# Gate-and-up part of a SwiGLU layer: every step block by block

## The chip, the cores and the metric

The kernel runs on one core of a Trainium2 chip. The time is that of the whole program on the device, in microseconds (us). A core has a matmul engine (TensorE, PE in the rows; PEld is its loading of weights), and VectorE (DVE), ScalarE (ACT) and GpSimd (POOL) for everything elementwise; SyncE (SP) issues the DMA transfers. Each engine works through its own instructions in order, and semaphores order the engines against each other.

## What is computed

Two layers of a streaming encoder, for 1024 prompt frames and 8 streams of 16 frames, so 1152 columns in all. Each layer has a mixer (attention and a short convolution, then a state-space mixer) and a SwiGLU feed-forward part. The change is in the first half of the latter:

```python
D_MODEL = 1024
D_FF = -(-8 * D_MODEL // (3 * 256)) * 256      # 2816

def swiglu(h, w_gate, w_up, w_down):
    return (jax.nn.silu(h @ w_gate) * (h @ w_up)) @ w_down

xp = xp + rmsnorm(swiglu(rmsnorm(xp, g[2]), *fw), g[3])
```

## The kernel before

All matmuls take f32 operands split into two f16 halves, a high part and the rest, and sum three products: high times high, low times high, high times low (`multiply`, L149 to L151). Activations are kept split in `x_hi` and `x_lo`. Weights arrive in f32 in `w_raw`, two slots; `split_hi` (L122, ACT) writes `w_hi`, and `split_lo` (L133, DVE) then writes `w_lo`, also two slots each. Unit u of the weights uses slot u % 2. SP loads unit u into its slot once unit u-2 is split (`load_weights`).

`stage_gate_up` computes silu(gate) times up for 2816 rows in 22 steps of 128 (`FT`), step i with one weight unit of the gate (slot s, j = 0) and one of the up matrix (j = 1), 128 x 1024 each. The 1152 columns are cut in three blocks of 384 (`BLOCKS`, `BW`). A product is one half j of one block b: 8 tiles of K with three matmuls each, 24 in all, into PSUM bank 3j+b (`f_gu` in the rows).

Behind a gate product: `scale` on DVE (bank times the norm factor `acc`, into `gate`, L1578), `silu` on ACT (L1543), a multiplication by `acc` on Pool (L1615). Behind an up product: `combine` on DVE (bank times gate, into `mid`, L1585), `high` on ACT (cast to f16 in `mid_hi`, L1547), and on Pool the rest in `mid_lo` (L1619, called the low part below). Pool runs all three multiplications of a step and then all three low parts, in both kernels. `gate` and `mid` have three slots, one a block.

`each_step` writes out steps 0 and 1 (`LEADING`) and step 21, and runs steps 2 to 20 in a loop. In the leading steps PE goes block by block, gate then up of each. Step 0 also holds the norm and residual of the stage before (`Start`). In the loop and in step 21 PE goes half by half, three gate products and then three up products. DVE runs in each step: three scales, w_lo of the next gate unit, three combines, w_lo of the next up unit. ACT runs likewise: three silus, w_hi, three highs, w_hi. A split waits until PE has made the last product that reads its slot: product 5 and product 6 of a leading step, product 3 and product 6 of another one (`split_next`, `split_u`). Before a step's products PE waits for both halves of its unit (`weights_split`).

The down projection follows in the same block (`stage_project_y`). Its units are 128 x 1408, and each of its products of one unit and one block has 33 matmuls. Its first unit is split in step 21.

Of the kernel before, what the change touches and what calls it, by code (L numbers as in the profile page):

```python
# [1468 lines left out]
def stage_gate_up(c, block, tag, s, mid_hi, mid_lo, post, pre, x_in, x_out, early):  # L1469
# [3 lines left out]
    with ExitStack() as ctx:  # L1473
# [11 lines left out]
        LEADING = 2  # L1485

        def acc_at(i, leading, j, b):

            return (2 * b + j if leading else 3 * j + b) + 1 + 6 * i

        def split_next(eng, split, j, i, leading, last):
            if leading:
                split(eng, s + 2 * i + j + 2, 0, acc_ready, 6 * i + 5 + j)
            else:
                split_u(c, eng, split, s, s + j, i, last, acc_ready)

        def each_step(engine, body):
            for i in range(LEADING):
                body(i, True, False)
            with engine.Fori(LEADING, FT - 1) as i:  # L1500
                body(i, False, False)
            body(FT - 1, False, True)
# [6 lines left out]
        @block.tensor  # L1509
        def _(pe):  # L1510
            def product(i, j, b, hook=None):
                if not (isinstance(i, int) and i == 0):
                    pe.wait_ge((scaled, mid_ready)[j], b - 2 + 3 * i)
                c.multiply(bank[3 * j + b][:, 0:BW], s + j, KD, c.x_hi, c.x_lo, 0, blk(b), True, True, hook
                           ).then_inc(acc_ready, 1)

            def first_step(b, j, hook):
                c.weights_split(pe, s + j)
                product(0, j, b, hook)

            def body(i, leading, last):
                if leading and i == 0:
                    lead.tensor(pe, first_step)
                elif leading:
                    for b in range(BLOCKS):
                        for j in range(2):
                            c.weights_split(pe, s + j, i)
                            product(i, j, b)
                else:
                    for j in range(2):  # L1530
                        c.weights_split(pe, s + j, i)
                        for b in range(BLOCKS):
                            product(i, j, b)

            each_step(pe, body)

        @block.scalar
        def _(act):
# [10 lines left out]
            def body(i, leading, last):  # L1549
                if leading and i == 0:  # L1550
                    split_next(act, c.split_hi, 0, 0, True, False)
                    lead.root(act, 2)
                    split_next(act, c.split_hi, 1, 0, True, False)
                    for b in range(BLOCKS):
                        silu(0, b)
                    for b in range(BLOCKS):
                        high(0, b)
                    return
                for b in range(BLOCKS):
                    silu(i, b)  # L1560
                split_next(act, c.split_hi, 0, i, leading, last)
                for b in range(BLOCKS):
                    high(i, b)
                split_next(act, c.split_hi, 1, i, leading, last)
# [4 lines left out]
        def _(dve):  # L1569
            lead.vector(dve)  # L1570

            def scale(i, leading, b):
                dve.wait_ge(acc_ready, acc_at(i, leading, 0, b))
                if leading:
# [5 lines left out]
            def combine(i, leading, b):  # L1580
                dve.wait_ge(acc_ready, acc_at(i, leading, 1, b))
# [5 lines left out]
            def body(i, leading, last):  # L1587
                if leading and i == 0:
                    scale(0, True, 0)
                    split_next(dve, c.split_lo, 0, 0, True, False)  # L1590
                    lead.factor(dve, 1)
                    scale(0, True, 1)
                    split_next(dve, c.split_lo, 1, 0, True, False)
# [7 lines left out]
                split_next(dve, c.split_lo, 0, i, leading, last)  # L1601
                for b in range(BLOCKS):
                    combine(i, leading, b)
                split_next(dve, c.split_lo, 1, i, leading, last)
# [1197 lines left out]
```

## Time and profile before

| | us |
|---|---|
| median of 3 runs | 3149.67 |
| lowest, highest | 3146.08, 3149.97 |
| the profiled execution | 3150.18 |
| its span, first to last instruction | 3148.4 |
| PE busy (matmuls) | 2974.7 (94%) |
| DVE, ACT, POOL busy | 1371.5, 917.1, 803.7 |

The mean granted clock of TensorE over the span is 0.969 of full speed (2.4 GHz). The two gate-and-up parts lie at 502 to 1033 us and 2313 to 2864 us of the span. A timeline row gives the start of an instruction, its length, engine, line, output and inputs, and in brackets the engine's idle time before it with what ended it; a row that ends in x3 holds three like instructions. The ends of matmuls are modelled, so the distance of their starts is what counts. Buffer numbers are left out of names: `f_gu` is any of the eight banks.

### The profile page before, as it was taken

The numbers are of one execution on the slowest core, as the hardware profiler recorded it, in microseconds if no ns is written. First come the engines' busy times: TensorE is split into PE (matmuls) and PEld (weight loads), VectorE is DVE, ScalarE is ACT, GpSimd is POOL, SyncE is SP. The second block draws the span as 40 slices with busy tenths as digits, with TensorE's granted clock in tenths as the row PEclk, the third lists the DMA queues.
The fourth block names the chain that finished last, engine by engine and source line by source line (L and its number), as shares of the span: only waits on it lengthen the run. The fifth ranks groups of instructions, "written<-read, shape, count | busy, mean of one in ns | idle before, by whom it ended". The sixth has DMA issues, their size and how long they took to land. (4 is left out here: it accounts for less than half of the span.)

```text
span 3148.4 us, 46408 instructions
## 1 busy us (share of the span) xinstructions
PE 2974.7 (94%) x17702; PEld 1778.1 (56%) x17702; DVE 1371.5 (44%) x2163; ACT 917.1 (29%) x1736; POOL 803.7 (26%) x783
## 2 busy tenths in 40 slices
PE   5899897999999999688999999999879999999997
PEld 3565554666666666454555555555445666666664
DVE  4355427222222111568758658659673222221113
ACT  4233234222222111334424424424342222221111
POOL 3010104222222000425515415416332222221002
PEclk8999998999999999788999999999989999999998
DMA  3200313111111111311120120120141111111113
GB/s 115 51 28 21 35 56 132 43 44 47 47 40 52 46 46 38 137 51 44 48 74 31 55 69 30 54 74 24 58 136 52 42 45 47 47 40 55 46 66 100
DMA packets 78970, 178.33 MB, mean 57 GB/s; under 512 B 15216, under 2 KB 43504, under 8 KB 78704
## 3 DMA queue, kind: packets, MB, share of 16 engines
q1 hardware_dynamic: 78832, 176.50, 17.6%
q8 instruction: 86, 1.41, 0.2%
q14 instruction: 52, 0.43, 0.1%
HBM read 147.53 MB, written 28.94 MB: 56 GB/s over the span
## 5 line engine op out<-in xcount | busy, mean ns | idle before, releaser
L149 PE MATMUL f_gu<-x_hi,w_hi 128*128 128x384 f16 x2112 | 692.2, 328 | 16.1 <-DVE x_lo L623 11.2
L150 PE MATMUL f_gu<-x_lo,w_hi 128*128 128x384 f16 x2112 | 692.2, 328 | 0.0
L151 PE MATMUL f_gu<-x_hi,w_lo 128*128 128x384 f16 x2112 | 692.1, 328 | 0.0
L133 DVE SCALAR_TENSOR_TENSOR w_lo<-w_raw,w_hi 128x1024 f16<-128x1024 f32 (+1 forms) x151 | 200.0, 1324 | 391.6 <-ACT w_hi L122 391.6
L151 PE MATMUL f_dn<-f_mid_hi,w_lo 128*128 128x384 f16 x1056 | 344.2, 326 | 0.0
L150 PE MATMUL f_dn<-f_mid_lo,w_hi 128*128 128x384 f16 x1056 | 344.2, 326 | 0.0
L149 PE MATMUL f_dn<-f_mid_hi,w_hi 128*128 128x384 f16 x1056 | 344.2, 326 | 0.0
L149 PEld LDWEIGHTS f_gu<-x_hi,w_hi 128*128 128x128 f16 x2112 | 207.5, 98 | 161.3 <-DVE x_lo L623 13.5
L150 PEld LDWEIGHTS f_gu<-x_lo,w_hi 128*128 128x128 f16 x2112 | 207.4, 98 | 139.4 <-issue 6.4
L151 PEld LDWEIGHTS f_gu<-x_hi,w_lo 128*128 128x128 f16 x2112 | 207.7, 98 | 138.5 <-issue 3.2
L1615 POOL TENSOR_TENSOR f_gu_gate<-f_gu_gate,acc 128x384 f32<-128x384 f32 x132 | 131.5, 997 | 384.4 <-ACT f_gu_gate L1543 384.4
L122 ACT ACTIVATE w_hi<-w_raw 128x1024 f16<-128x1024 f32 (+1 forms) x151 | 167.9, 1114 | 210.4 <-PE f_dn L151 194.1
L1619 POOL TENSOR_TENSOR f_mid_lo<-f_gu_mid,f_mid_hi 128x384 f32 x132 | 120.1, 912 | 373.0 <-ACT f_mid_hi L1547 373.0
L1578 DVE TENSOR_TENSOR f_gu_gate<-f_gu,acc 128x384 f32<-128x384 f32 x132 | 73.6, 557 | 307.6 <-PE f_gu L151 307.2
L1585 DVE TENSOR_TENSOR f_gu_mid<-f_gu,f_gu_gate 128x384 f32<-128x384 f32 x132 | 73.0, 557 | 296.8 <-PE f_gu L151 295.2
L1543 ACT ACTIVATE f_gu_gate<-f_gu_gate 128x384 f32<-128x384 f32 x132 | 68.8, 523 | 390.0 <-DVE f_gu_gate L1578 390.0
L1547 ACT CAST f_mid_hi<-f_gu_mid 128x384 f32 (+1 forms) x132 | 67.3, 512 | 382.3 <-DVE f_gu_mid L1585 382.3
L491 POOL TENSOR_TENSOR y<-y,f_dn_tail_xr 128x384 f32<-128x384 f32 x16 | 17.1, 1083 | 492.7 <-DVE y L394 492.7
L149 PEld LDWEIGHTS f_dn<-f_mid_hi,w_hi 128*128 128x128 f16 x1056 | 103.7, 98 | 67.8
L151 PEld LDWEIGHTS f_dn<-f_mid_hi,w_lo 128*128 128x128 f16 x1056 | 103.3, 98 | 68.3
L150 PEld LDWEIGHTS f_dn<-f_mid_lo,w_hi 128*128 128x128 f16 x1056 | 103.3, 98 | 67.8
L150 PE MATMUL ss_seg<-x_lo,w_hi 128*128 128x384 f16 x384 | 126.4, 329 | 0.0
(367 smaller groups left out, 5528.4 us busy)
## 6 DMA issues: line engine op xcount, KB each, us to landing
w_raw<-in_gate_up SPq DMA_DIRECT2D x88, 512.0 KB, 3.5
w_raw<-in_ssm_w SPq DMA_DIRECT2D x56, 512.0 KB, 3.6
w_raw<-in_down SPq DMA_DIRECT2D x32, 704.0 KB, 4.1
mid_x<-y SPq DMA_DIRECT2D x18, 768.0 KB, 4.3
w_raw<-in_ab_w_in SPq DMA_DIRECT2D x18, 512.0 KB, 3.5
ss_state<-in_state SPq DMA_DIRECT2D x32, 256.0 KB, 3.5
out_new_state<-ss_state SPq DMA_DIRECT2D x32, 256.0 KB, 2.2
f_dn_tail_xr<-mid_x SPq DMA_DIRECT2D x8, 768.0 KB, 5.3
```

Of the source, the lines that this page charges most:

```text
L122: self.nc.scalar.activation(self.w_hi[:, u % 2, 0:cols], self.w_raw[:, u % 2, 0:cols], AF.Copy, scale=WSCALE).then_inc(self.w_hi_ready, 1)
L133: self.nc.vector.scalar_tensor_tensor(self.w_lo[:, u % 2, 0:cols], self.w_raw[:, u % 2, 0:cols], WSCALE, self.w_hi[:, u % 2, 0:cols], ALU. ...
L149: self.nc.tensor.matmul(out, wh, xh, start=(first and k == 0), stop=False)
L150: self.nc.tensor.matmul(out, wh, xl, start=False, stop=False)
L151: mm = self.nc.tensor.matmul(out, wl, xh, start=False, stop=(last and k == k_tiles - 1))
L491: c.nc.gpsimd.tensor_tensor(y, y, self.xr[:, n % self.slots, j], ALU.add).then_inc(self.x_pool, 1)
L1543: nc.scalar.activation(gate[:, b, :], gate[:, b, :], AF.Silu).then_inc(sil_ready, 1)
L1547: nc.scalar.copy(mid_hi[:, ds(i, 1), blk(b)], mid[:, b, :].unsqueeze(1)).then_inc(hi_ready, 1)
L1578: nc.vector.tensor_tensor(gate[:, b, :], bank[b][:, 0:BW], c.acc[:, blk(b)], ALU.mult).then_inc(scaled, 1)
L1585: nc.vector.tensor_tensor(mid[:, b, :], bank[3 + b][:, 0:BW], gate[:, b, :], ALU.mult).then_inc(mid_ready, 1)
L1615: nc.gpsimd.tensor_tensor(gate[:, b, :], gate[:, b, :], c.acc[:, blk(b)], ALU.mult).then_inc(gate_ready, 1)
L1619: nc.gpsimd.tensor_tensor(mid_lo[:, ds(i, 1), blk(b)], mid[:, b, :].unsqueeze(1), mid_hi[:, ds(i, 1), blk(b)], ALU.subtract).then_inc(lo_r ...
```

## The change

All steps now go block by block on PE. The second step and the last one use the same code as the loop. The gate split waits for product 5 and the up split for product 6 in every step. On DVE the combine of a block now comes behind the scale of the next block, and on ACT the high of a block behind the silu of the next one; the split of the gate unit stands between high 1 and high 2 (on DVE between combine 1 and combine 2). Step 0, Pool and SP are as they were. Number of instructions and their sizes do not change.

```diff
--- before.py
+++ after.py
@@ -1482,22 +1482,20 @@
                      (1, 3, 5))
         acc_ready, scaled, sil_ready, gate_ready, mid_ready, hi_ready, lo_ready = (
             c.sem(f"{tag}_{x}") for x in ("acc", "scaled", "sil", "gate", "mid", "hi", "lo"))
-        LEADING = 2
-
-        def acc_at(i, leading, j, b):
-
-            return (2 * b + j if leading else 3 * j + b) + 1 + 6 * i
-
-        def split_next(eng, split, j, i, leading, last):
-            if leading:
-                split(eng, s + 2 * i + j + 2, 0, acc_ready, 6 * i + 5 + j)
+        def acc_at(i, j, b):
+
+            return 2 * b + j + 1 + 6 * i
+
+        def split_next(eng, split, j, i, last):
+            if last:
+                split(eng, s + j + 2 + 2 * i, 0, acc_ready, 5 + j + 6 * i)
             else:
-                split_u(c, eng, split, s, s + j, i, last, acc_ready)
+                split(eng, s + j + 2, i, acc_ready, 5 + j + 6 * i)
 
         def each_step(engine, body):
-            for i in range(LEADING):
-                body(i, True, False)
-            with engine.Fori(LEADING, FT - 1) as i:
+            body(0, True, False)
+            body(1, False, False)
+            with engine.Fori(2, FT - 1) as i:
                 body(i, False, False)
             body(FT - 1, False, True)
 
@@ -1518,19 +1516,14 @@
                 c.weights_split(pe, s + j)
                 product(0, j, b, hook)
 
-            def body(i, leading, last):
-                if leading and i == 0:
+            def body(i, first, last):
+                if first:
                     lead.tensor(pe, first_step)
-                elif leading:
-                    for b in range(BLOCKS):
-                        for j in range(2):
-                            c.weights_split(pe, s + j, i)
-                            product(i, j, b)
-                else:
+                    return
+                for b in range(BLOCKS):
                     for j in range(2):
                         c.weights_split(pe, s + j, i)
-                        for b in range(BLOCKS):
-                            product(i, j, b)
+                        product(i, j, b)
 
             each_step(pe, body)
 
@@ -1548,9 +1541,9 @@
 
             def body(i, leading, last):
                 if leading and i == 0:
-                    split_next(act, c.split_hi, 0, 0, True, False)
+                    split_next(act, c.split_hi, 0, 0, False)
                     lead.root(act, 2)
-                    split_next(act, c.split_hi, 1, 0, True, False)
+                    split_next(act, c.split_hi, 1, 0, False)
                     for b in range(BLOCKS):
                         silu(0, b)
                     for b in range(BLOCKS):
@@ -1558,10 +1551,11 @@
                     return
                 for b in range(BLOCKS):
                     silu(i, b)
-                split_next(act, c.split_hi, 0, i, leading, last)
-                for b in range(BLOCKS):
-                    high(i, b)
-                split_next(act, c.split_hi, 1, i, leading, last)
+                    if b:
+                        high(i, b - 1)
+                split_next(act, c.split_hi, 0, i, last)
+                high(i, 2)
+                split_next(act, c.split_hi, 1, i, last)
 
             each_step(act, body)
 
@@ -1570,15 +1564,15 @@
             lead.vector(dve)
 
             def scale(i, leading, b):
-                dve.wait_ge(acc_ready, acc_at(i, leading, 0, b))
-                if leading:
+                dve.wait_ge(acc_ready, acc_at(i, 0, b))
+                if leading is True:
                     dve.wait_ge(lead.factor_ready, b + 1)
                 if not (isinstance(i, int) and i == 0):
                     dve.wait_ge(mid_ready, b - 2 + 3 * i)
                 nc.vector.tensor_tensor(gate[:, b, :], bank[b][:, 0:BW], c.acc[:, blk(b)], ALU.mult).then_inc(scaled, 1)
 
             def combine(i, leading, b):
-                dve.wait_ge(acc_ready, acc_at(i, leading, 1, b))
+                dve.wait_ge(acc_ready, acc_at(i, 1, b))
                 dve.wait_ge(gate_ready, b + 1 + 3 * i)
                 if not (isinstance(i, int) and i == 0):
                     dve.wait_ge(lo_ready, b - 2 + 3 * i)
@@ -1587,10 +1581,10 @@
             def body(i, leading, last):
                 if leading and i == 0:
                     scale(0, True, 0)
-                    split_next(dve, c.split_lo, 0, 0, True, False)
+                    split_next(dve, c.split_lo, 0, 0, False)
                     lead.factor(dve, 1)
                     scale(0, True, 1)
-                    split_next(dve, c.split_lo, 1, 0, True, False)
+                    split_next(dve, c.split_lo, 1, 0, False)
                     lead.factor(dve, 2)
                     scale(0, True, 2)
                     for b in range(BLOCKS):
@@ -1598,10 +1592,11 @@
                     return
                 for b in range(BLOCKS):
                     scale(i, leading, b)
-                split_next(dve, c.split_lo, 0, i, leading, last)
-                for b in range(BLOCKS):
-                    combine(i, leading, b)
-                split_next(dve, c.split_lo, 1, i, leading, last)
+                    if b:
+                        combine(i, leading, b - 1)
+                split_next(dve, c.split_lo, 0, i, last)
+                combine(i, leading, 2)
+                split_next(dve, c.split_lo, 1, i, last)
 
             each_step(dve, body)
```

PE inside the loop, where the first product of a step ends and the second begins (`f0_gu0` and `f0_gu1` are the gate banks of blocks 0 and 1, `f0_gu3` the up bank of block 0). Before:

```order
L149 MATMUL f0_gu0<-x_hi,w_hi 128x384
L150 MATMUL f0_gu0<-x_lo,w_hi 128x384
L151 MATMUL f0_gu0<-x_hi,w_lo 128x384
L1513 REGISTER_ALU
L149 MATMUL f0_gu1<-x_hi,w_hi 128x384
```

After:

```order
L149 MATMUL f0_gu0<-x_hi,w_hi 128x384
L150 MATMUL f0_gu0<-x_lo,w_hi 128x384
L151 MATMUL f0_gu0<-x_hi,w_lo 128x384
L138 REGISTER_ALU
L149 MATMUL f0_gu3<-x_hi,w_hi 128x384
```

The second product is now the up product of block 0, with the wait for its weights (L138) ahead of it.

DVE in step 1, which is written out and has the order that the loop has, without its register instructions (`f0_gu0` to `f0_gu2` are gate banks, `f0_gu3` to `f0_gu5` up banks). Before:

```order
L1578 TENSOR_TENSOR f0_gu_gate<-f0_gu0,acc 128x384
L1578 TENSOR_TENSOR f0_gu_gate<-f0_gu1,acc 128x384
L1578 TENSOR_TENSOR f0_gu_gate<-f0_gu2,acc 128x384
L133 SCALAR_TENSOR_TENSOR w_lo<-w_raw,w_hi 128x1024
L1585 TENSOR_TENSOR f0_gu_mid<-f0_gu3,f0_gu_gate 128x384
L1585 TENSOR_TENSOR f0_gu_mid<-f0_gu4,f0_gu_gate 128x384
L1585 TENSOR_TENSOR f0_gu_mid<-f0_gu5,f0_gu_gate 128x384
L133 SCALAR_TENSOR_TENSOR w_lo<-w_raw,w_hi 128x1024
```

After:

```order
L1572 TENSOR_TENSOR f0_gu_gate<-f0_gu0,acc 128x384
L1572 TENSOR_TENSOR f0_gu_gate<-f0_gu1,acc 128x384
L1579 TENSOR_TENSOR f0_gu_mid<-f0_gu3,f0_gu_gate 128x384
L1572 TENSOR_TENSOR f0_gu_gate<-f0_gu2,acc 128x384
L1579 TENSOR_TENSOR f0_gu_mid<-f0_gu4,f0_gu_gate 128x384
L133 SCALAR_TENSOR_TENSOR w_lo<-w_raw,w_hi 128x1024
L1579 TENSOR_TENSOR f0_gu_mid<-f0_gu5,f0_gu_gate 128x384
L133 SCALAR_TENSOR_TENSOR w_lo<-w_raw,w_hi 128x1024
```

Two of the three combines moved ahead of the gate unit's w_lo, the second of them between the last scale and that w_lo.

ACT in the same step. Before:

```order
L1543 ACTIVATE f0_gu_gate<-f0_gu_gate 128x384 x3
L122 ACTIVATE w_hi<-w_raw 128x1024
L1547 CAST f0_mid_hi<-f0_gu_mid 128x384 x3
L122 ACTIVATE w_hi<-w_raw 128x1024
L1500 UNCONDITIONAL_BRANCH
```

After:

```order
L1536 ACTIVATE f0_gu_gate<-f0_gu_gate 128x384 x2
L1540 CAST f0_mid_hi<-f0_gu_mid 128x384
L1536 ACTIVATE f0_gu_gate<-f0_gu_gate 128x384
L1540 CAST f0_mid_hi<-f0_gu_mid 128x384
L122 ACTIVATE w_hi<-w_raw 128x1024
L1540 CAST f0_mid_hi<-f0_gu_mid 128x384
L122 ACTIVATE w_hi<-w_raw 128x1024
```

A cast now stands between the last silu and the gate unit's w_hi, and the two w_hi are one cast apart instead of three.

## Rows read from the trace of the kernel before

**Rows 1.** Stages by windows: time, then busy us (and count) per engine, granted clock, DMA

```profile
560.00:1010.00 450.00, 450.00 (x2771) 270.96 (x2770) 113.38 (x156) 97.54 (x156) 111.39 (x117) 1.00 0.14 46
```

**Rows 2.** The page: groups with busy us, mean ns, idle before; DMA issues with landing

```profile
L149 PE MATMUL f_gu<-x_hi,w_hi 128*128 128x384 f16 x2112 | 692.2, 328 | 16.1 <-DVE x_lo L623 11.2
...
L1619 POOL TENSOR_TENSOR f_mid_lo<-f_gu_mid,f_mid_hi 128x384 f32 x132 | 120.1, 912 | 373.0 <-ACT f_mid_hi L1547 373.0
...
w_raw<-in_gate_up SPq DMA_DIRECT2D x88, 512.0 KB, 3.5
```

**Rows 3.** Timeline of PE: start us, length us, instruction; product 6, step 1; step 2

```profile
561.42 0.33 PE L149 MATMUL f_gu<-x_hi,w_hi 128*128 128x384 f16 x1
...
565.32 0.33 PE L149 MATMUL f_gu<-x_hi,w_hi 128*128 128x384 f16 x1
```

**Rows 4.** Timeline of ACT: end of step 1, then the gate split of the last step

```profile
562.22 0.52 ACT L1543 ACTIVATE f_gu_gate<-f_gu_gate 128x384 f32<-128x384 f32 x1 [7.28 <-DVE f_gu_gate L1578]
...
562.64 1.04 ACT L122 ACTIVATE w_hi<-w_raw 128x1024 f16<-128x1024 f32 x1
...
1022.85 1.36 ACT L122 ACTIVATE w_hi<-w_raw 128x1408 f16<-128x1408 f32 x1
```

**Rows 5.** Timeline of DVE inside the loop, step 3

```profile
602.72 1.23 DVE L133 SCALAR_TENSOR_TENSOR w_lo<-w_raw,w_hi 128x1024 f16<-128x1024 f32 x1 [1.53 <-ACT w_hi L122]
...
604.68 0.56 DVE L1585 TENSOR_TENSOR f_gu_mid<-f_gu,f_gu_gate 128x384 f32<-128x384 f32 x1 [0.74 <-PE f_gu L151]
```

**Rows 6.** Timeline of DVE: end of steps 0 and 1, then the last step

```profile
543.45 1.01 DVE L1585 TENSOR_TENSOR f_gu_mid<-f_gu,f_gu_gate 128x384 f32<-128x384 f32 x2
...
561.62 0.56 DVE L1578 TENSOR_TENSOR f_gu_gate<-f_gu,acc 128x384 f32<-128x384 f32 x1 [7.24 <-PE f_gu L151]
...
563.79 1.23 DVE L133 SCALAR_TENSOR_TENSOR w_lo<-w_raw,w_hi 128x1024 f16<-128x1024 f32 x1 [1.60 <-ACT w_hi L122]
...
568.02 1.93 DVE L133 SCALAR_TENSOR_TENSOR w_lo<-w_raw,w_hi 128x1024 f16<-128x1024 f32 x1 [1.61 <-ACT w_hi L122]
...
1024.31 1.62 DVE L133 SCALAR_TENSOR_TENSOR w_lo<-w_raw,w_hi 128x1408 f16<-128x1408 f32 x1 [1.93 <-ACT w_hi L122]
```

**Rows 7.** Timeline of DVE: two weight splits outside this part

```profile
494.23 1.62 DVE L133 SCALAR_TENSOR_TENSOR w_lo<-w_raw,w_hi 128x1024 f16<-128x1024 f32 x1 [1.28 <-ACT w_hi L122]
...
1364.37 1.22 DVE L133 SCALAR_TENSOR_TENSOR w_lo<-w_raw,w_hi 128x1024 f16<-128x1024 f32 x1
```

**Rows 8.** Timeline of PE: the matmul that waited for the split at 1364.37

```profile
1365.69 0.48 PE L149 MATMUL ss_zt<-x_hi,w_hi 128*128 128x384 f16 x1 [5.04 <-DVE w_lo L133]
```

**Rows 9.** Timeline of ACT inside the loop, step 3

```profile
601.64 1.04 ACT L122 ACTIVATE w_hi<-w_raw 128x1024 f16<-128x1024 f32 x1
...
605.37 0.51 ACT L1547 CAST f_mid_hi<-f_gu_mid 128x384 f32 x1 [2.68 <-DVE f_gu_mid L1585]
```

**Rows 10.** Timeline of Pool: four adds in a row, then the end of step 1

```profile
493.77 5.46 POOL L491 TENSOR_TENSOR y<-y,ao_tail_xr 128x384 f32<-128x384 f32 x4
...
562.82 0.99 POOL L1615 TENSOR_TENSOR f_gu_gate<-f_gu_gate,acc 128x384 f32<-128x384 f32 x1 [6.80 <-ACT f_gu_gate L1543]
...
566.22 2.65 POOL L1619 TENSOR_TENSOR f_mid_lo<-f_gu_mid,f_mid_hi 128x384 f32 x3 [2.40 <-ACT f_mid_hi L1547]
```

**Rows 11.** Timeline of Pool inside the loop, beside the split at 602.72

```profile
601.82 0.99 POOL L1615 TENSOR_TENSOR f_gu_gate<-f_gu_gate,acc 128x384 f32<-128x384 f32 x1 [2.82 <-ACT f_gu_gate L1543]
```

**Rows 12.** Timeline of PE: three gaps and the matmuls behind them

```profile
544.15 0.32 PE L149 MATMUL f_gu<-x_hi,w_hi 128*128 128x384 f16 x1 [2.32 <-DVE f_gu_mid L1585]
...
545.15 0.53 PE L149 MATMUL f_gu<-x_hi,w_hi 128*128 128x384 f16 x1
...
548.35 0.40 PE L150 MATMUL f_gu<-x_lo,w_hi 128*128 128x384 f16 x1
...
1800.53 0.33 PE L149 MATMUL ss_zt<-x_hi,w_hi 128*128 128x384 f16 x1 [1.58 <-ACT ss_pad L2187]
...
2376.41 0.32 PE L149 MATMUL f_gu<-x_hi,w_hi 128*128 128x384 f16 x1 [2.33 <-DVE f_gu_mid L1585]
```

## The prediction

> **What bounds the kernel now.** I read the stages by windows first, then the page's costliest groups, then single instructions in order of time. The whole gate-and-up loop is TensorE (PE) alone: from 560 to 1010 us it is busy 450.00 of 450.00 us at a granted clock of 1.00 [rows 1]. The part's matmuls have 16.1 us of idle time in front of them over both layers, 11.2 of it for x_lo in step 0 [rows 2] and 2.32 and 2.33 for f_gu_mid, at the second product of step 1 [rows 12]. So in steps 2 to 21 the order of products has nothing to win on PE. What is to be read is slack: how long before PE needs it is each step's weight pair ready, before and after.
>
> The unit is one product: 24 matmuls, 8 tiles of K times hi*hi, lo*hi, hi*lo. They start 0.16 us apart, and one product takes 3.90 us (561.42 to 565.32) [rows 3]; a step of six takes 23.4 us. Before, in the loop the gate weights are last read by the third product of a step and needed again behind the sixth: three products, 11.7 us, for a renewal (w_hi on ACT, w_lo on DVE) of 1.04 + 1.23 us [rows 4, 5].
>
> **The change part by part.**
> *PE.* Same 144 matmuls a step, same data; only banks and weight halves alternate. Nothing by itself. But now gate weights are read by products 1, 3, 5 and needed behind product 6, up weights by 2, 4, 6 and needed behind 1. Each renewal has one product, 3.90 us, instead of three.
>
> *Is that enough?* The kernel before already does it once a layer, at the end of step 1, and the rows there are my ruler. Call S the start of the scale of block 2 behind the fifth product: S = 561.62, which is 0.20 us after product 6 began (561.42) [rows 3, 6]. Without a stall the next step's first matmul starts at S+3.70 (565.32). There: scale at S, silu at S+0.60, w_hi at S+1.02 to S+2.06, w_lo at S+2.17 to S+3.40 [rows 4, 6], and PE shows no gap [rows 3]. A w_lo that ends is followed by the matmul that waits 0.10 us later (1365.59 to 1365.69) [rows 7, 8]. So w_lo may end at S+3.60 at the latest; 0.20 us were to spare.
>
> *What the changed order adds to that chain.* DVE now runs scale 2, combine 1, w_lo, combine 2, w_lo; ACT runs silu 2, high 1, w_hi, high 2, w_hi. Combine 1 has had its product for one product's time, but stands behind scale 2: S+0.47 to S+1.03 (spacing of such a pair: 1.01 - 0.56 = 0.45 to 0.47 [rows 6], length 0.56 [rows 5]). High 1 waits for it; in the loop a cast starts 0.13 us after its combine ends (605.24 to 605.37) [rows 5, 9]: S+1.16. The next ACT instruction follows its predecessor by 0.42 us (562.22 to 562.64) [rows 4], so w_hi runs from S+1.58 to S+2.62, and w_lo is ready to start at S+2.66 (0.04 later, 602.68 to 602.72 [rows 5, 9]). Uncontended it ends at S+3.89: 0.29 us too late.
>
> *Pool.* Its code is the same, but what meets what is not. It does gate 2 at S+1.20 to S+2.19 (562.82) and then, since high 0 is now long done, the low part of block 0 at once, where before it waited for the casts. Its length is 0.91 [rows 2], and three in a row take 2.65 us, so 0.87 apart [rows 10]; behind the gate instruction I take S+2.16 to S+3.07. w_lo does not run beside it. At 568.02 a w_lo met the third low part (to 568.87) and took 1.93 instead of 1.23 us: it ended at 569.95, 1.08 us after the Pool instruction [rows 6, 10]. So the end is S+3.07+1.08 = S+4.15, the first matmul S+4.25, and the **stall 0.55 us** a step. This does not hang on the small terms of the ACT chain: any w_lo that asks between S+2.16 and S+3.07 ends there.
>
> The Trainium skill, page "SBUF — State Buffer", section "Who interferes with whom", says that DVE instructions with two SBUF inputs contend with a GpSimd instruction that reads SBUF, and that the one that issued first keeps the shared pair for its whole length while the other fully blocks. By that rule w_lo would need its full 1.23 us behind Pool, end at S+4.30, and each stall would be 0.70 us, 30 us in all by an estimate; the row at 568.02 shows 1.08, and the row decides.
>
> *The up weights.* Call L the end of the gate half's w_lo. PE restarts at L+0.10 and needs the up half one product later, so by L+3.90. Combine 2 L-0.09 to L+0.47, high 2 L+0.60, w_hi L+1.02 to L+2.06, w_lo L+2.10 to L+3.33; Pool's last low part is over at about L+2.2, and an overlap of 0.09 us cost nothing at 602.72 [rows 5, 11]. Ready 0.57 us early. No second stall; that margin is the cover, and it costs one for one if gone.
>
> *Weights from HBM.* Each raw half is still asked for as soon as its split is done, a step ahead of use: 3.5 us to land [rows 2] against about 19. The two loads of a step now start some 3.4 us apart instead of 12, and nothing waits for them.
>
> *First and last step.* Step 0 and the 2.32 us stall behind it are unchanged (combine 0 of step 0 comes late either way). The boundary into the down projection was covered by three products; now its splits are 1408 wide: w_hi 1.36, w_lo 1.62 us [rows 4, 6]. w_hi ends near S+2.96, w_lo is free to start near S+3.0, Pool just ending, and ends at S+4.62; first matmul S+4.72: 1.02 us. The second half of the down weights is needed only three products of 33 matmuls later.
>
> *Clock.* Idle PE can cost the clock: after the 2.32 us stall, matmuls start 0.32 us apart (the 1.2 GHz level) from 545.15 to 548.35, ten of them, 1.6 us lost [rows 12]. The same 2.33 us before 2376.41 brought no such stretch in the second layer, nor did a gap of 1.58 us before 1800.53: the matmuls behind them are shown 0.32 to 0.33 us long, the length at the 2.4 GHz level, against 0.53 in the slow stretch [rows 12]. Stalls of 0.55 us, 24 us apart, I take at nothing.
>
> **The sum.** Boundaries 1 to 2 up to 20 to 21 are 20 a layer: 20 x 0.55 = 11.0, with 1.02 for the down boundary 12.0, two layers 24.0 us. The profiled execution took 3150.18 us (span 3148.4), 0.5 over the median of 3149.67. So 3174.2 beside it, 3173.7 beside the median: 0.8% slower.
>
> **Rivals.**
> *No wait for Pool.* If w_lo runs beside Pool unhindered, the stall is 0.29 us: 2 x (20 x 0.29 + 1.02) = 13.6 us, 3163. The w_lo of 568.02 speaks against it.
> *Pool keeps its turn.* Low part 1 follows low part 0 directly; if it goes first, w_lo ends at S+3.94+1.08 = S+5.02, stall 1.42, in all near 60 us, 3210. Against it: at 494.23 a w_lo was asked for amid four Pool instructions in a row and took 1.62 us, so it got in between two of them [rows 7, 10].
> *Clock drop at each stall.* Up to 1.6 us more at 42 places: 24 + 67 = 91 us, 3241; a third of them, 3196. The 1.58 us gap speaks against it.
> *Hidden after all (not slower).* The mechanism is at the same boundary: w_lo done by S+3.60. It decides at 0.55 us of chain: if combine 1 and high 1 slipped in front of scale 2 and silu 2, and Pool's low part with them, the chain would be that of step 1 before, S+3.40, and the sum zero, 3149.7. For it: that boundary did hold, with 0.20 us to spare. Against it: the order of DVE and ACT is fixed in the code, scale 2 ahead of combine 1. There is no stall in steps 2 to 21 to gain from; the half-clock stretch of 1.6 us could go away, too little to count.
> *More than the sum.* If the 0.57 us margin of the up weights fails by some 0.2 us a step, 8 us more, which I count with the forecast.
>
> **How the numbers follow.** The forecast with its neighbours 0.1 to 0.2 us either side 0.66; no wait for Pool 0.12; Pool keeps its turn 0.07; clock 0.07; hidden 0.08. A measurement tells about 0.2%, 6.3 us, from no change; that is 0.15 us a boundary. Faster by more than that 0.02 and within it 0.06 come out of the hidden case, slower 0.92. The range runs from just under the case without the port wait, 3160, to the forecast with a clock drop at one boundary in three, 3196, which also holds stalls of up to 1.0 us; outside lie the hidden case and the far ends of Pool and clock.
>
> **What would show it.** In the loop, a PE idle time before the first matmul of a step, released by w_lo, about 20 a layer of 0.5 to 0.6 us and one near 1.0 at the down projection; steps 23.95 us apart; w_lo of the gate half stretched from 1.23 to about 1.5 us with Pool's low part 0 beside it, the up half 1.23. Low part 1 on Pool near 1.9 us. A step of 23.7 says no port wait, one of 24.8 says Pool twice, matmuls 0.32 us apart in the loop say clock. A w_lo that ends before S+3.60, or a wait on anything but w_lo, makes the account wrong.

## The result and the profile after

The changed kernel takes 3179.14 us (median of 4 runs, 3175.45 to 3180.61), the kernel before 3149.82 us beside it (4 runs, 3146.08 to 3153.53). The ratio is 1.0093, 95% interval 1.0081 to 1.0105: slower by 29.3 us, where 24.0 were forecast.

From the page of the kernel after, the group of the part's matmuls, the group of the w_lo splits and that of Pool's low parts (busy us, mean ns of one, idle time in front):

```profile
L149 PE MATMUL f_gu<-x_hi,w_hi 128*128 128x384 f16 x2112 | 693.4, 328 | 36.5 <-DVE w_lo L133 19.7
L133 DVE SCALAR_TENSOR_TENSOR w_lo<-w_raw,w_hi 128x1024 f16<-128x1024 f32 (+1 forms) x151 | 209.5, 1387 | 394.5 <-ACT w_hi L122 394.5
L1614 POOL TENSOR_TENSOR f_mid_lo<-f_gu_mid,f_mid_hi 128x384 f32 x132 | 160.7, 1233 | 21.5 <-ACT f_mid_hi L1540 21.5
```

The matmuls do the same work in the same time (693.4 against 692.2 us), but in front of them stand 36.5 us of idle time, where [rows 2] had 16.1, and most of it is now ended by w_lo, for which they never waited in the loop before. Pool's low part has become 1233 ns on average, from 912 [rows 2].

The waits of all engines from 575 to 1020 us of the kernel after (us in total, times, longest) show how regular it is:

```profile
DVE w_lo L133 <- ACT w_hi L122: 58.5, 36, 1.6
...
PEld f_gu L149 <- issue: 16.2, 18, 0.9
...
PE f_gu L149 <- DVE w_lo L133: 9.3, 18, 0.5
```

That is 18 waits in one layer's loop, one a step, none longer than 0.52 us. The first full step of the loop, by windows from first matmul to first matmul (length, busy time of PE, PEld, DVE, ACT, Pool, then granted clock, DMA share, GB/s):

```profile
564.92:589.01 24.09, 23.57 (x144) 14.00 (x145) 5.79 (x9) 5.02 (x8) 6.62 (x7) 1.00 0.15 44
```

A step takes 24.09 us instead of 23.4, at an unchanged granted clock of 1.00 (the 2.4 GHz level). The chain at its end (scale 2 and combine 1 on DVE, high 1 and the gate unit's w_hi on ACT, the gate product of block 2 and two low parts on Pool, w_lo on DVE, the first matmul on PE), from the timelines of DVE, ACT, Pool and PE:

```profile
584.64 0.56 DVE L1572 TENSOR_TENSOR f_gu_gate<-f_gu,acc 128x384 f32<-128x384 f32 x1 [6.69 <-PE f_gu L151]
585.11 0.55 DVE L1579 TENSOR_TENSOR f_gu_mid<-f_gu,f_gu_gate 128x384 f32<-128x384 f32 x1
...
587.28 1.50 DVE L133 SCALAR_TENSOR_TENSOR w_lo<-w_raw,w_hi 128x1024 f16<-128x1024 f32 x1 [1.62 <-ACT w_hi L122]
```

```profile
585.78 0.51 ACT L1540 CAST f_mid_hi<-f_gu_mid 128x384 f32 x1
586.20 1.05 ACT L122 ACTIVATE w_hi<-w_raw 128x1024 f16<-128x1024 f32 x1
```

```profile
585.83 1.00 POOL L1610 TENSOR_TENSOR f_gu_gate<-f_gu_gate,acc 128x384 f32<-128x384 f32 x1 [6.72 <-ACT f_gu_gate L1536]
586.78 2.77 POOL L1614 TENSOR_TENSOR f_mid_lo<-f_gu_mid,f_mid_hi 128x384 f32 x2
```

```profile
589.01 0.33 PE L149 MATMUL f_gu<-x_hi,w_hi 128*128 128x384 f16 x1 [0.52 <-DVE w_lo L133]
```

With S = 584.64, the start of scale 2 as in the prediction: combine 1 at S+0.47, high 1 at S+1.14, w_hi at S+1.56, Pool's low part 0 from S+2.14 to S+3.05 (with the 0.91 us of [rows 2]), w_lo asked for at S+2.64 and done at S+4.14, first matmul S+4.37. Without a stall it would be S+3.70. The page shows 0.52 us as idle, since a matmul's shown length (0.33) is twice the 0.16 at which they follow one another; from start to start 0.69 us are lost (24.09 - 23.40 = 0.69).

Where the 29.3 us are: in both layers the stretch from step 2's first matmul to the down part's took 468.0 us before and 482.0 after (564.92 to 1046.89), 14.0 more, and the boundary of steps 1 and 2 takes 0.69; two layers, 29.3. The 2.32 us in front of step 1's second product [rows 12] are there as before. The two profiled executions lie 30.4 us apart (3180.61 and 3150.18); the 1.1 us left over are small shifts elsewhere, such as stretches at half clock that fall differently in the two, one of them behind that stall in the second layer.

### The profile page after: what moved, and what is told of

It reads as the page before. It is cut to its first block and busy times, and to the rows that moved or that the text cites. A ratio compares the mean times of both kernels' runs of the same rounds, so it can differ in the third digit from the quotient of the medians.

```text
span 3178.8 us, 46568 instructions
## 1 busy us (share of the span) xinstructions
PE 2982.2 (94%) x17702; PEld 1773.3 (56%) x17702; DVE 1371.6 (43%) x2163; ACT 917.4 (29%) x1736; POOL 841.7 (26%) x783
## 5 line engine op out<-in xcount | busy, mean ns | idle before, releaser
L149 PE MATMUL f_gu<-x_hi,w_hi 128*128 128x384 f16 x2112 | 693.4, 328 | 36.5 <-DVE w_lo L133 19.7
L133 DVE SCALAR_TENSOR_TENSOR w_lo<-w_raw,w_hi 128x1024 f16<-128x1024 f32 (+1 forms) x151 | 209.5, 1387 | 394.5 <-ACT w_hi L122 394.5
L1614 POOL TENSOR_TENSOR f_mid_lo<-f_gu_mid,f_mid_hi 128x384 f32 x132 | 160.7, 1233 | 21.5 <-ACT f_mid_hi L1540 21.5
L149 PE MATMUL ss_seg<-x_hi,w_hi 128*128 128x384 f16 x384 | 126.4, 329 | 0.0
L151 PE MATMUL ss_seg<-x_hi,w_lo 128*128 128x384 f16 x384 | 126.3, 329 | 0.0
```

The source lines that it names most:

```text
L133: self.nc.vector.scalar_tensor_tensor(self.w_lo[:, u % 2, 0:cols], self.w_raw[:, u % 2, 0:cols], WSCALE, self.w_hi[:, u % 2, 0:cols], ALU. ...
L149: self.nc.tensor.matmul(out, wh, xh, start=(first and k == 0), stop=False)
L151: mm = self.nc.tensor.matmul(out, wl, xh, start=False, stop=(last and k == k_tiles - 1))
L1614: nc.gpsimd.tensor_tensor(mid_lo[:, ds(i, 1), blk(b)], mid[:, b, :].unsqueeze(1), mid_hi[:, ds(i, 1), blk(b)], ALU.subtract).then_inc(lo_r ...
```

## The experiments

All are one launch of the whole kernel with its full work, timed beside the kernel before on the same chip; a stretch of the trace decides where the medians (they differ by some 2 us from one group of runs to another) can't.

**hi_first: what ACT's order costs.** ScalarE of after, with the split ahead of high 1:

```diff
-                for b in range(BLOCKS):
-                    silu(i, b)
-                    if b:
-                        high(i, b - 1)
+                silu(i, 0)
+                silu(i, 1)
+                high(i, 0)
+                silu(i, 2)
                 split_next(act, c.split_hi, 0, i, last)
+                high(i, 1)
                 high(i, 2)
```

> The changed kernel, but on ACT the gate unit's w_hi stands behind silu 2 and ahead of high 1; DVE, Pool and PE as changed. S is the start of scale 2. Theory (late w_lo, set by high 1 and then by Pool's low part): w_hi starts at S+1.02 instead of S+1.56, w_lo asks at S+2.10 while Pool is still in its gate multiplication (to S+2.19), gets in before low part 0 and ends near S+3.3, under the S+3.60 or so that PE needs. No stall at the step boundaries, steps of 23.4 us, 3149 to 3152 us. If Pool's low part 0 goes first all the same, w_lo still ends at S+4.15 and nothing changes: steps of 24.09, 3179 us. Rival (block by block costs PE something of its own): well over 3155 us with no wait for w_lo shown.

Measured: 3155.82 us (10 runs), ratio 1.0015, interval 1.0006 to 1.0025, above the 3149 to 3152 us expected. The loop's stalls are gone: from step 2 to the down part 469.0 us, 0.95 more than before, all of it at the down part. One stall stayed where none was expected, at the boundary of steps 1 and 2, 0.69 us. The trace of hi_first tells why. At that boundary, whose steps are written out, DVE and Pool:

```profile
563.76 1.99 DVE L133 SCALAR_TENSOR_TENSOR w_lo<-w_raw,w_hi 128x1024 f16<-128x1024 f32 x1 [1.14 <-ACT w_hi L122]
```

```profile
563.74 2.77 POOL L1615 TENSOR_TENSOR f_mid_lo<-f_gu_mid,f_mid_hi 128x384 f32 x2
```

and one step later, in the loop:

```profile
587.78 1.23 DVE L133 SCALAR_TENSOR_TENSOR w_lo<-w_raw,w_hi 128x1024 f16<-128x1024 f32 x1 [1.07 <-ACT w_hi L122]
```

```profile
587.84 2.81 POOL L1615 TENSOR_TENSOR f_mid_lo<-f_gu_mid,f_mid_hi 128x384 f32 x2
```

Where Pool starts 0.02 us ahead, w_lo takes 1.99 us; where w_lo starts 0.06 us ahead, it takes its 1.23 and the Pool instruction is the one that is late. Who gets in first is settled by hundredths of a microsecond.

**pool_apart: what Pool's low part costs.** Pool of after with low part 0 ahead of the gate product of block 2, and low part 1 behind w_lo:

```diff
-                for b in range(BLOCKS):
+                def low(b):
                     pool.wait_ge(hi_ready, b + 1 + 3 * i)
+                    if b == 1:
+                        pool.wait_ge(c.w_lo_ready, s + 3 + 2 * i)
...
+                of_gate(0)
+                of_gate(1)
+                low(0)
+                of_gate(2)
+                low(1)
+                low(2)
```

> The changed kernel, but on Pool low part 0 comes ahead of gate multiplication 2, and low part 1 waits until the gate unit's w_lo is written; nothing else moves. Theory (0.26 us of each stall is w_lo waiting for Pool's low part 0): w_lo is 1.23 us long instead of 1.50, ends at S+3.88, steps of 23.83 us, the stall at the down projection unchanged near 0.97; 29.3 less 2 x 20 x 0.27 us is 18.5, so 3168 us. Rival (Pool plays no part, w_lo is long for another reason): steps of 24.09 and 3179 us.

Measured: 3173.03 us (4 runs), ratio 1.0058, interval 1.0041 to 1.0075. Timelines of DVE and PE in pool_apart:

```profile
589.63 1.23 DVE L133 SCALAR_TENSOR_TENSOR w_lo<-w_raw,w_hi 128x1024 f16<-128x1024 f32 x1 [1.62 <-ACT w_hi L122]
```

```profile
591.09 0.33 PE L149 MATMUL f_gu<-x_hi,w_hi 128*128 128x384 f16 x1 [0.25 <-DVE w_lo L133]
```

w_lo is back at 1.23 us, the idle time is 0.25 instead of 0.52, a step 23.82 us instead of 24.09. So 0.27 of the 0.69 us are Pool's. From the trace the sum is 18.6 us above before. The ratio of 1.0058 stands for 18.3 us, its interval for 12.9 to 23.6; the two medians themselves (3173.03 and 3150.86) are 22.2 us apart, so the size of the effect rests on the trace.

**hi_and_pool: both of them.** The edits of hi_first and pool_apart together; TensorE keeps the block-by-block order throughout.

> Edit: both of hi_first and pool_apart on top of after: ScalarE splits the next gate weights before high 1, and GpSimd does low part 0 ahead of the gate product of block 2 and low parts 1 and 2 behind the w_lo pass. TensorE keeps the block-by-block order in all steps. Same work, same result. Theory (the price of after is those two delays in the one product that the renewal has, each removable without touching TensorE's order): no stall in the loop, none at step 1 to 2 (where hi_first alone kept 0.69 us because low part 0 got in ahead of the w_lo pass by hundredths of a us), and at the down part the stall falls from 0.95 us to what the longer tile needs, w_hi from scale 2 + 1.02, 1.37 long, and w_lo 1.62 long: about 0.5 us. Sum over the two layers about 1 us above before: 3151 to 3152 us, ratio 1.0003, some 2 us below hi_first. Rival (TensorE's block-by-block order has a price of its own, or the waiting GpSimd hands the delay to the next step's scale or combine): 3154 us or more, with stalls at the step boundaries or at the up products.

Measured: 3153.12 us (10 runs) beside 3149.90, ratio 1.0009, interval 0.9999 to 1.0019. That median lies 1 to 2 us above the expected one and the interval holds both answers (0.3 below to 6 us above before), so here the trace must speak. Its waits from 545 to 1035 us hold no wait of PE in front of `f_gu`; the only one of PE is 0.3 us in front of the down part:

```profile
DVE w_lo L133 <- ACT w_hi L122: 57.4, 42, 1.9
...
POOL f_mid_lo L1618 <- DVE w_lo L133: 28.6, 21, 2.1
...
PEld f_gu L149 <- issue: 3.2, 19, 0.2
```

The only delay that it has in the first layer and the kernel before has not is at the down part, where the first matmul follows 0.67 us behind the last one instead of 0.16: 0.51 us, as expected, and the second layer shows the same 0.51. Pool waits 28.6 us for w_lo, and nobody waits for Pool. The block-by-block order on TensorE can thus be had at no price in the loop. After's cost is two delays of its renewal, high 1 ahead of w_hi and low part 0 ahead of w_lo.

**pe_only: TensorE's order alone.** TensorE block by block, DVE and ACT in the order of before (all scales, then split, then all combines).

> Block by block on PE as changed, but DVE and ACT in the order of the kernel before (three scales, w_lo, three combines, w_lo; three silus, w_hi, three highs, w_hi). Theory: no wait for the gate unit (w_lo ends at S+3.3 to S+3.4 as at the end of step 1 before), but the up unit's w_lo now ends at S+8.3, as it did at 569.95 before, while PE wants it at S+7.5: 0.8 us a step at the second product, 0.5 at the down projection, in all 34 us, 3184 us, with steps of 24.2 us. Rival (the other engines' order costs the time, not the distance between use and renewal): near 3150 us.

Measured: 3156.98 us (10 runs), ratio 1.0017, interval 1.0007 to 1.0026. A miss: 0.8 us a step and 34 us in all had been expected, and the loop lost 0.07 a step. Step 2's second product and the down part did come late, by 0.84 and 0.52 us; with 19 times 0.07 that is 2.7 us a layer, 5.4 in all, and the medians are 6.1 apart. DVE and Pool of pe_only at the first of these, and one step on:

```profile
564.09 1.94 DVE L133 SCALAR_TENSOR_TENSOR w_lo<-w_raw,w_hi 128x1024 f16<-128x1024 f32 x1 [1.61 <-ACT w_hi L122]
...
588.27 1.23 DVE L133 SCALAR_TENSOR_TENSOR w_lo<-w_raw,w_hi 128x1024 f16<-128x1024 f32 x1 [1.62 <-ACT w_hi L122]
```

```profile
562.29 2.66 POOL L1612 TENSOR_TENSOR f_mid_lo<-f_gu_mid,f_mid_hi 128x384 f32 x3 [2.40 <-ACT f_mid_hi L1540]
...
586.55 3.72 POOL L1612 TENSOR_TENSOR f_mid_lo<-f_gu_mid,f_mid_hi 128x384 f32 x3 [2.42 <-ACT f_mid_hi L1540]
```

Pool's three low parts start 0.87 us apart, so the third begins 1.74 us behind the first, at 564.03 and at 588.29. In the first case w_lo asks 0.06 us later (564.09) and is stretched to 1.94; in the loop it asks 0.02 us earlier (588.27), takes 1.23, and Pool's group grows from 2.66 to 3.72. My expectation had carried the stretched w_lo of the one place into every step. It also shows that a Pool instruction next in line does not keep its turn: w_lo got in between the second and the third.

**others_only: the other engines' order alone.** DVE, ACT and Pool as in after, TensorE half by half from step 1 on:

```diff
-                for b in range(BLOCKS):
-                    for j in range(2):
-                        c.weights_split(pe, s + j, i)
+                for j in range(2):
+                    c.weights_split(pe, s + j, i)
+                    for b in range(BLOCKS):
```

> Edit: VectorE, ScalarE and GpSimd in the order of after (combine b-1 behind scale b, high b-1 behind silu b, both splits behind the fifth product), but TensorE goes half by half from step 1 on, the three products of gate, then the three of up. Same work, same result. Theory (the cost of after is that its renewal of the gate weights must fit within one product, 3.9 us): here the gate weights are free after the third product of a step, but the split is still asked only once combine of block 1 and high 1 are done, that is behind the fifth product; the gate weights are needed next behind the sixth, so the renewal again has one product only, as in after, but the chain in front of it differs: scale 2 came two products earlier, so combine 1 is not held behind it. w_hi would begin about 1.1 us behind the end of the fifth product where after has it at 1.56 us, w_lo would end about 3.4 to 3.7 us behind it with TensorE needing it at 3.9: no stall or one under 0.1 us a step, a median of 3149 to 3154 us. Rival (it is the order of the other engines itself that costs, whatever TensorE does): the loop's steps keep about 0.5 us of stall, 3165 us or more.

Measured: 3148.26 us (10 runs) beside 3150.44, ratio 0.9994, interval 0.9985 to 1.0003. No stall as in after, although the renewal has one product here too: in this run as well the split waits for the fifth product, and its weights are due behind the sixth. What differs is the chain in front of it. Scale 2 has come two products earlier, so combine 1 starts at once, and from its start to w_lo's end there are 3.40 us (721.29 to 724.69), where after has 4.14 from scale 2's start. But a step takes 23.51 us, not 23.40. The last matmul of the step below began at 724.67, so that the next was due at 724.84. It came at 724.93 (DVE, then PE):

```profile
721.29 0.56 DVE L1579 TENSOR_TENSOR f_gu_mid<-f_gu,f_gu_gate 128x384 f32<-128x384 f32 x1 [2.88 <-PE f_gu L151]
...
723.47 1.22 DVE L133 SCALAR_TENSOR_TENSOR w_lo<-w_raw,w_hi 128x1024 f16<-128x1024 f32 x1 [1.62 <-ACT w_hi L122]
```

```profile
724.93 0.34 PE L149 MATMUL f_gu<-x_hi,w_hi 128*128 128x384 f16 x1
```

The weights were there 0.15 us before they were due, and the matmul still came 0.09 late. From w_lo's end to the first matmul there are 0.24 us, as in after (588.78 to 589.01, 0.23), and not the 0.10 of [rows 7, 8]. About 4 us of loss from that (some 18 steps, two layers, 0.11 us) and 1.0 at the down parts stand against the stall at step 1's second product, which is gone here as in one_leading (below); the interval holds no change.

**bank_wait_first and bank_wait_again: TensorE's waits in the other order.** In the loop the awaited values depend on the step, and PE as compiled waits for w_lo in an instruction of its own (L139) ahead of the first weight load; the written-out last step of after has none at L139. In after, the wait for the free bank stands behind that for the weights. Here it stands ahead:

```diff
                 if not (isinstance(i, int) and i == 0):
                     pe.wait_ge((scaled, mid_ready)[j], b - 2 + 3 * i)
+                    c.weights_split(pe, s + j, i)
...
                     for j in range(2):
-                        c.weights_split(pe, s + j, i)
                         product(i, j, b)
```

> The changed kernel, but PE waits for its bank before it waits for the weights, so that inside the loop the waits on w_hi and w_lo sit on the first weight load and not on a register instruction ahead of it. After the change the first matmul of a step in the loop starts 0.23 us behind the end of w_lo, and 0.10 us in the written-out last step. Theory (the register instruction behind the wait is the 0.13 us): 0.10 us in the loop too, steps of 23.96 us, 2 x 19 x 0.13 = 5 us less, 3174 us. Rival (the latency belongs to the contended w_lo or to the loop's branch): 24.09 and 3179 us.

Measured: 3180.38 us (4 runs), ratio 1.0083, interval 1.0066 to 1.0100; a step 23.99 us where 23.96 was expected, from step 2 to the down part 480.1 instead of 482.0. The trace showed most of the gain, the median did not, so both kernels were timed again side by side.

> Edit: none, the kernel after as it is, as the partner of bank_wait_again on the same chip. Expected by every theory: 3179 us, 24.09 us a step in the loop, 13.9 us more than before between step 2 and the down part in each layer.

> Edit: after, with TensorE's wait for the free bank put ahead of its wait for the split weights (as in bank_wait_first, now timed in more rounds beside after on the same chip). Theory (a wait with a value from a register in front of the first weight load starts the load 0.13 us later than a wait on the load itself would): the loop's steps take 23.99 us in place of 24.09, 18 or 19 steps in 2 layers, 3.6 us in all, a median 3 to 4 us below that of after_again, and step 2 to the down part 480.1 us in place of 481.96. Rival (the gain in the trace is taken back elsewhere): medians within 1 us of one another.

Measured: after_again 3181.34 us (5 runs), ratio 1.0098, interval 1.0082 to 1.0113; bank_wait_again 3176.95 (6 runs), 1.0086, 1.0072 to 1.0099. The medians differ by 4.4 us, 3.6 were expected; the two intervals overlap, so by times alone it is likely, not settled. The traces settle the part in the loop. PE of bank_wait_again, two steps 23.99 us apart, and the w_lo in front of the second, which ends at 609.74:

```profile
585.90 0.32 PE L149 MATMUL f_gu<-x_hi,w_hi 128*128 128x384 f16 x1 [0.42 <-DVE w_lo L133]
609.89 0.32 PE L149 MATMUL f_gu<-x_hi,w_hi 128*128 128x384 f16 x1 [0.43 <-DVE w_lo L133]
```

```profile
608.24 1.50 DVE L133 SCALAR_TENSOR_TENSOR w_lo<-w_raw,w_hi 128x1024 f16<-128x1024 f32 x1 [1.62 <-ACT w_hi L122]
```

The release takes 0.15 us instead of 0.23, with the same w_lo of 1.50 us, and not the 0.10 expected. The traces show what PE's sequencer does in between. In the loop of after the wait at L139 is followed, once a step, by a register instruction for the bank's wait (L1511); bank_wait_again has none of that kind in its loop. The first two rows are after's loop, the third is bank_wait_again's written-out last step (PEldq is the sequencer in front of the weight loads; the lengths are in ns, and then come the first and last start in us):

```profile
L139 PEldq EVENT_SEMAPHORE  x38: 51/51/51, 564.7 to 1003.5; - x38
L1511 PEldq FUSED_REGOPS  x19: 37/37/37, 564.8 to 998.5; - x19
```

```profile
L139 PEldq EVENT_SEMAPHORE  x1: 51/51/51, 1017.5 to 1017.5; - x1
```

So the difference of 0.09 us goes with that register instruction. The other 0.05 go with the wait at L139 itself, and not with the loop: where the written-out last step of bank_wait_again has such a wait, w_lo ends at 1017.50 and the matmul starts at 1017.64, 0.14 or 0.15 later; and in the loop of pe_only, at the second product of a step, no L139 stands in between, w_lo ends at 589.50 (588.27 + 1.23) and the matmul starts at 589.60, after 0.10.

**one_leading: the opposite direction.** The kernel before, with one edit: LEADING = 1 for 2, so that step 1 too goes half by half.

> Edit: the kernel before, with LEADING = 1 in place of 2: step 1 of the gate-and-up part too goes half by half. Same work, same result. Theory: the stall of 2.32 us at the second product of step 1 (in before, after and all the variants so far) is there because step 1 in the block-by-block order needs the up weights one product behind the gate weights while step 0 asked for them late; half by half they are needed three products later, 11.7 us, and the stall goes, some 2.3 to 2.5 us in each of the two layers, perhaps 1.6 us more in a layer where TensorE's clock falls to its lower level behind the stall: 3143 to 3146 us, ratio 0.998 to 0.9985. Rival: the time comes back at the next wait (the stall moves to the first product of step 1 or step 2, whose weights are then asked later, or the clock falls elsewhere): 3149 to 3151 us.

Measured: 3140.72 us (6 runs, 3136.30 to 3142.28) beside 3150.44, ratio 0.9969, interval 0.9957 to 0.9981: 9.7 us faster, more than the 4 to 7 expected, and faster than both kernels. The stall at step 1's second product is gone in both layers, but not for the reason expected. Up weights that came late were not its cause: in the kernel before the w_lo in front of it ends at 540.42, and the matmul waits until 544.15 for combine 0 of step 0 (543.45 to 544.01 [rows 6]), which frees its bank and stands behind the norm's reciprocal and scale 2 on DVE:

```profile
539.19 1.23 DVE L133 SCALAR_TENSOR_TENSOR w_lo<-w_raw,w_hi 128x1024 f16<-128x1024 f32 x1 [2.13 <-ACT w_hi L122]
540.33 2.54 DVE L631 RECIPROCAL acc<-acc 128x384 f32<-128x384 f32 x1
542.98 0.56 DVE L1578 TENSOR_TENSOR f_gu_gate<-f_gu,acc 128x384 f32<-128x384 f32 x1
```

Half by half, that bank is needed two products later. The window from 525 to 550 us shows the rest; first the kernel before, then one_leading:

```profile
525.00:550.00 25.00, 21.37 (x110) 11.48 (x109) 16.64 (x21) 11.28 (x19) 10.11 (x10) 0.93 0.23 74
```

```profile
525.00:550.00 25.00, 23.61 (x133) 13.29 (x132) 19.08 (x24) 13.03 (x23) 10.99 (x12) 1.00 0.27 91
```

The granted clock is 1.00 where it was 0.93: the half-clock stretch behind the stall [rows 12] is gone too. From the part's first matmul to the down part's it is 526.95 us instead of 531.07 in the first layer, 4.1 less, which is the stall from start to start (2.65 - 0.16 = 2.49) and the 1.6 us of the stretch. In the second layer, where before had no such stretch, it is 2.1 less (541.08 to 539.01, from the first matmul of `x_hi` to the down part's). So the two parts give 6.2 us by the trace, and the two profiled executions are 7.9 us apart. The stretch comes in most executions but not in all: in the nine traces that have the stall (all but others_only and one_leading) it follows 14 of the 18 stalls, in the two that have not there is none at that place. An estimate from that is 2 x (2.49 + 1.6 x 14/18) = 7.5 us for the edit; the interval of the ratio is 6.0 to 13.5 us. What the medians have beyond it stays open.

## Why the prediction was right, and where not

**Right: the direction and the place.** One wait a step, released by w_lo, at the first matmul, in the loop; no second one at the up half (its w_lo takes 1.23 us); Pool's low part 0 in front. The chain was worked out to within 0.02 us at each link up to w_lo's end: predicted S+4.15, measured S+4.14. Combine 1 and high 1 ahead of w_hi did add 0.54 us (S+1.02 predicted without them, S+1.56 measured), and without that (hi_first) the loop's stalls vanish. w_lo ended 1.09 us behind Pool's low part 0, predicted 1.08 from [rows 6, 10]; without Pool (pool_apart) 0.27 us are gone, which was to be 0.26 by the sum (S+4.15 against S+3.89).

**Mis-sized: the release of 0.10 us.** The term "first matmul 0.10 us after w_lo" came from a place outside this loop, in another form [rows 7, 8]. At the first product of a step in the loop it is 0.23. That makes 0.69 of 0.55 us: 0.14 at 19 boundaries in two layers, 5.3 us, and with that practically the whole miss (29.3 against 24.0). Where step 20 is followed by the written-out last step, the kernel after has 1020.92 + 1.50 = 1022.42 for w_lo's end and 1022.52 for the matmul, 0.10 and a loss of 0.55, to the hundredth what was forecast for all. A wait of the same compiled form would have been the ruler to look for; the traces of before had none in this place, since PE never waited for w_lo in its loop.

**The down boundary:** forecast 1.02, measured 0.97 (w_lo ends at 1046.78, the matmul starts at 1046.89). Both of these boundaries, on DVE and on PE of the kernel after:

```profile
1020.92 1.50 DVE L133 SCALAR_TENSOR_TENSOR w_lo<-w_raw,w_hi 128x1024 f16<-128x1024 f32 x1 [1.62 <-ACT w_hi L122]
...
1045.16 1.62 DVE L133 SCALAR_TENSOR_TENSOR w_lo<-w_raw,w_hi 128x1408 f16<-128x1408 f32 x1 [1.93 <-ACT w_hi L122]
```

```profile
1022.52 0.32 PE L149 MATMUL f_gu<-x_hi,w_hi 128*128 128x384 f16 x1 [0.39 <-issue]
...
1046.89 0.32 PE L149 MATMUL f_dn<-f_mid_hi,w_hi 128*128 128x384 f16 x1 [0.81 <-issue]
```

**The clock:** a stall of 0.52 us once in 24 us did not lower it; the windows of the loop say 1.00 throughout. The stall of 2.32 us at step 1's second product did, and in the second layer after shows such a stretch too (some ten matmuls 0.32 us apart), where before had none: behind a stall of that length it came 14 times out of 18 (one_leading), so the prediction's contrast of the two layers was one of execution, not of place.

**The rivals.** *No wait for Pool* (3163) falls by the 1.50 us of w_lo. *Pool keeps its turn* (3210) falls by pe_only and by after itself: low part 1 waited. *Clock drop at each stall* falls by the windows. *Hidden after all* named 0.55 us of chain as the point from which it decides; hi_and_pool takes out the two delays (0.54 and 0.27 us of chain, together more than 0.55), with TensorE's new order kept, and its loop has no stall.

**The whole-instruction block.** The rule of the Trainium skill, page "SBUF — State Buffer", section "Who interferes with whom", gave by the estimate 0.70 us a stall and 30 us in all, nearer to the 29.3 than my 24.0. By the trace that is a coincidence: w_lo ended at S+4.14 and not at S+4.30, and the difference was made up by 0.13 us of release on PE. Where the release is 0.10, at the boundary into the last step, the loss is 0.55. By that rule, too, the one that issued first goes first, and here the traces agree (hi_first, pe_only); but w_lo took 1.09 us behind Pool's end, not 1.23.

## What to carry to other kernels

Before interleaving two streams of weights, write down how many products each buffer has between its last read and its next use. Going from three to one left a chain of 3.4 us, which nobody saw before, little more than 0.1 us of room: the bare chain still fits, as hi_and_pool shows, and what is put ahead of the split beyond that room counts in full, once a step (0.54 and 0.27 us were added, 0.69 lost). A release time is to be read at a wait of the same compiled form: the first product's wait in the loop cost 0.13 us more than the ruler, 38 times in this kernel, and the loop as such was not the reason (pe_only). Where a tuned lead-in has a stall, ask first whether the lead-in's order is needed at all: using the plain order from one step earlier made this kernel 9.7 us faster by the medians, 6.2 of them seen in the trace of the two parts.

## What the runs showed of the hardware that I had not expected

DVE's w_lo and Pool's subtraction exclude one another so sharply that which of them starts first, by 0.02 to 0.06 us, changes w_lo from 1.23 to 1.99 us (hi_first) and Pool's three low parts from 2.66 to 3.72 us (pe_only). The same code can therefore be cheap in the loop and dear in the step that is written out in front of it.

TensorE's first matmul came 0.10 us after w_lo's end where no instruction of its own at L139 waits for w_lo (the last step and the down part of after, the second product of a step in the loop of pe_only), 0.15 where one does (bank_wait_again, in the loop and in the written-out last step), and 0.23 to 0.24 where a register instruction for the bank's wait follows it (the loop of after). In others_only this costs 0.1 us a step even though the data is there before it is due.
